# Expert rows through device memory by indexed DMA in place of one-hot matmuls

## The diff under test

The tokens' normalised rows are written to device memory (`x_rows`). VectorE works out, for each token and each of its two experts, its row in the list of an expert and its row among the products. GpSimd's indexed DMA scatters the token numbers to `slot_list`, reads that back as `slot_u`, and then fetches the rows of each round from `x_rows` by it; eight transposes put them where the gather matmuls put them before. The products of a round are stored to `products` by a DMA, and once seven experts are stored, each token's two rows are fetched back by indexed DMA and GpSimd multiplies them by the gates and adds them to `xs`, in the last round. Rows of the last expert read zeros there; its products still go through the one-hot matmul, as round 0's gather does. `add_products`, the spreading matmuls of rounds 0 to 7, the per-round turned `sel` and the last additions of `acc` are gone.

```diff
@@ -483,8 +500,12 @@
                 link(ins)
                 nc.gpsimd.tensor_tensor(im, im, st_t[j % 2][:], ALU.add).then_inc(rotated, 1)
 
+            nc.gpsimd.memset(zeros[:], 0.0).then_inc(zeros_set, 1)
             pool.wait_ge(params_in, 16)
             load_params(0)
+            pool.wait_ge(zeros_set, 1)
+            pool.dma_start(products[CAP * E:CAP * E + CAP, :], zeros[:]).then_inc(zeros_out, 16)
+            pool.dma_start(slot_list.rearrange("(p j) o -> p (j o)", p=P), zeros[:, 0:JOBS].bitcast(mybir.dt.uint32)).then_inc(zeros_out, 16)
             nc.gpsimd.memset(kz[:], 0.0).then_inc(kz_zero, 1)
             make_matrices(0)
             load_gate(gate_m, b_ada[0, G_M * D:(G_M + 1) * D], gbias_in)
...
@@ -512,6 +533,69 @@
             pool.wait_ge(x_updated, 6)
             load_gate(gate_m, final_g, fg_in)
 
+            pool.wait_ge(normed, 2 * 3 + TT)
+            pool.dma_start(x_rows.rearrange("(t p) d -> p t d", p=P), xn[:]).then_inc(x_rows_out, 16)
+            pool.wait_ge(zeros_out, 32)
+            pool.wait_ge(rows_known, 1)
+            for t in range(TT):
+                for c in range(2):
+                    nc.gpsimd.indirect_dma_start(
+                        slot_list, bass.IndirectOffsetOnAxis(ap=list_u[:, t, c:c + 1], axis=0),
+                        token_u[:, t:t + 1], None).then_inc(listed, 16)
+            pool.wait_ge(listed, 64)
+            pool.dma_start(slot_u[:], slot_list.rearrange("(s j) o -> s (j o)", s=CAP)).then_inc(slots_in, 16)
+            pool.wait_ge(slots_in, 16)
+            pool.wait_ge(x_rows_out, 16)
+            routed_more = pool.value_load(over[0:1, 0:1], min_val=0, max_val=1)
+
+            def fetch(job):
+
+                pool.wait_ge(gathered, 2 * job)
+                col = min(job, JOBS - 1)
+                nc.gpsimd.indirect_dma_start(
+                    xg[:], None, x_rows, bass.IndirectOffsetOnAxis(ap=slot_u[:, col:col + 1], axis=0)).then_inc(rows_in, 16)
+
+            def store(job, dst):
+
+                pool.wait_ge(y_out, 2 * (job + 1))
+                pool.dma_start(dst[CAP * job:CAP * job + CAP, :], y_sb[:]).then_inc(y_stored, 16)
+
+            def own_rows(jobs, src):
+
+                pool.wait_ge(y_stored, 16 * jobs)
+                for t in range(TT):
+                    for c, dst in ((0, acc), (1, xn)):
+                        nc.gpsimd.indirect_dma_start(
+                            dst[:, t, :], None, src,
+                            bass.IndirectOffsetOnAxis(ap=row_u[:, t, c:c + 1], axis=0)).then_inc(own_in, 16)
+                pool.wait_ge(own_in, 16 * 2 * TT)
+                G = nc.gpsimd.tensor_tensor
+                link = chain(pool, own_step)
+                for t in range(TT):
+                    G(acc[:, t, :], acc[:, t, :], g1[:, t:t + 1].to_broadcast([P, D]), ALU.mult)
+                    link(G(xn[:, t, :], xn[:, t, :], g2[:, t:t + 1].to_broadcast([P, D]), ALU.mult))
+                    link(G(acc[:, t, :], acc[:, t, :], xn[:, t, :], ALU.add))
+                    link(G(acc[:, t, :], acc[:, t, :], gate_f1[:], ALU.mult))
+                    ins = G(xs[:, t, :], xs[:, t, :], acc[:, t, :], ALU.add)
+                ins.then_inc(combined, 1)
+
+            store(0, products)
+            fetch(1)
+            for job in range(1, E):
+                store(job, products)
+                fetch(job + 1)
+            with pool.If(routed_more > 0):
+                pool.wait_ge(y_stored, 16 * E)
+                pool.dma_start(products_all[0:CAP * E, :], products[0:CAP * E, :]).then_inc(moved, 16)
+                pool.dma_start(products_all[CAP * JOBS:, :], products[CAP * E:, :]).then_inc(moved, 16)
+                pool.wait_ge(moved, 32)
+                for job in range(E, JOBS):
+                    store(job, products_all)
+                    fetch(job + 1)
+                own_rows(JOBS, products_all)
+            with pool.Else():
+                own_rows(E, products)
+
 
         @block.scalar
         def _(act):
...
@@ -668,10 +753,16 @@
                     act.wait_ge(hg_mod, 2 * job + h + 1)
                     nc.scalar.copy(hg_hi[:, 4 * h:4 * h + 4, :], hg[:, 4 * h:4 * h + 4, :]).then_inc(hg_high, 1)
 
-            def products_out(job):
+            def turn_last():
+
+                act.wait_ge(sel_turned, 1)
+                nc.scalar.copy(selT[:].rearrange("p t n -> p (t n)"), ps[:, 4, 0:T]).then_inc(selT_ready, 1)
+
+            def products_out(job, first=False):
 
                 act.wait_ge(e_free, U0 + UPJ * job + SPLITS)
-                act.wait_ge(scattered, 2 * job)
+                if not first:
+                    act.wait_ge(y_stored, 16 * job)
                 for h in range(2):
                     nc.scalar.copy(y_sb[:, 512 * h:512 * h + 512], ps[:, 6 + h, :]).then_inc(y_out, 1)
 
...
@@ -687,11 +778,9 @@
                     if k == 1:
                         if first:
                             gathered_high(0)
+                            turn_last()
                             act.wait_ge(zeroed, 1)
-                        products_out(job)
-                    if k == 6:
-                        act.wait_ge(sel_turned, job + 1)
-                        nc.scalar.copy(selT[:].rearrange("p t n -> p (t n)"), ps[:, 4, 0:T]).then_inc(selT_ready, 1)
+                        products_out(job, first)
                     g = (k - 5) // 4
                     if (k - 5) % 4 == 0 and 0 <= g < FG:
                         act.wait_ge(e_free, U0 + UPJ * job + SPLITS + 2 * (4 * g + 4))
...
@@ -1056,11 +1147,26 @@
             dve.wait_ge(routed, 1)
             more = dve.value_load(over[0:1, 0:1], min_val=0, max_val=1)
 
-            def choose(job):
+            def choose(job, dst):
 
                 for t in range(TT):
-                    TS(sel[:, t, :], iota, rank[:, t, bass.ds(job, 1)], chosen[:, t, bass.ds(job, 1)],
+                    TS(dst[:, t, :], iota, rank[:, t, job:job + 1], chosen[:, t, job:job + 1],
                        ALU.is_equal, ALU.mult).then_inc(sel_made, 1)
+
+            def find_rows():
+
+                for c, oh in ((0, oh1), (1, oh2)):
+                    link(TTo(ohg[:], oh[:], rank[:, :, 0:E], ALU.mult))
+                    link(V.tensor_reduce(row_f[:, :, c], ohg[:], AX, ALU.add))
+                link(TS(over_cap[:], row_f[:], float(CAP), None, ALU.is_ge))
+                link(STT(row_f[:], over_cap[:], -float(CAP), row_f[:], ALU.mult, ALU.add))
+                link(STT(over_cap[:], over_cap[:], float(E), idx_f[:, :, 0:2], ALU.mult, ALU.add))
+                link(STT(list_f[:], row_f[:], float(JOBS), over_cap[:], ALU.mult, ALU.add))
+                V.tensor_copy(list_u[:], list_f[:])
+                link(STT(row_f[:], over_cap[:], float(CAP), row_f[:], ALU.mult, ALU.add))
+                link(TS(row_f[:], row_f[:], float(CAP), None, ALU.add))
+                V.tensor_copy(row_u[:], row_f[:])
+                V.tensor_copy(token_u[:], const("token")).then_inc(rows_known, 1)
 
             def gathered_mod(job):
 
...
@@ -1077,17 +1183,9 @@
                     TTo(hg_lo[:, 4 * h:4 * h + 4, :], hg[:, 4 * h:4 * h + 4, :],
                         hg_hi[:, 4 * h:4 * h + 4, :].bitcast(F32), ALU.subtract).then_inc(hg_ready, 1)
 
-            def add_products(job):
-
-                dve.wait_ge(added, 4 * job)
-                for t in range(TT):
-                    dve.wait_ge(scattered, 2 * job + t + 1)
-                    for h in range(2):
-                        part = slice(512 * h, 512 * h + 512)
-                        STT(acc[:, t, part], ps[:, (4, 5, 1, 3)[2 * t + h], :], gate_of[:, t, bass.ds(job, 1)],
-                            acc[:, t, part], ALU.mult, ALU.add).then_inc(added, 1)
-
-            choose(0)
+            choose(0, sel)
+            choose(E - 1, sel_last)
+            find_rows()
 
             def dve_one(job, first=False):
                 for k in range(PER_JOB):
...
@@ -1101,12 +1199,7 @@
                         gathered_mod(0)
                         gathered_low(0)
 
-                        link(V.memset(selT[:], 0.0))
-                        link(V.memset(ps[:, 6:8, :], 0.0))
-                        V.memset(acc[:], 0.0).then_inc(zeroed, 1)
-                        dve.wait_ge(zeroed, 1)
-                    if k == 3:
-                        add_products(job)
+                        V.memset(ps[:, 6:8, :], 0.0).then_inc(zeroed, 1)
                     g = (k - 5) // 4
                     if (k - 5) % 4 == 0 and 0 <= g < FG:
                         dve.wait_ge(e_silu, FG * job + g + 1)
...
@@ -1117,9 +1210,6 @@
                         hi = eT_hi[:, 4 * g:4 * g + 4, :].rearrange("p f n -> p (f n)").bitcast(F32)
                         TTo(eT_lo[:, 4 * g:4 * g + 4, :].rearrange("p f n -> p (f n)"), ps[:, 4 + g % 2, :], hi,
                             ALU.subtract).then_inc(eT_ready, 1)
-                    if k == 31:
-                        dve.wait_ge(sel_turned, job + 1)
```

(80 more changed lines are left out.)

## The program it belongs to

```python
top_vals, top_idx = lax.top_k(hf @ w_router, 2)
gates = jax.nn.softmax(top_vals, axis=-1)
# every chosen (token, expert) pair, tokens of one expert packed in blocks of 128 rows
def expert_block(args):
    xb, e = args
    return (jax.nn.silu(xb @ w_gate[e]) * (xb @ w_up[e])) @ w_down[e]   # 1024 -> 3584 -> 1024
ys = ys_buf.reshape(R, d)[dest] * w_sorted[:, None]
out = jnp.zeros((T, d), hf.dtype).at[tok].add(ys)
x = x + g_f * out
return rms_norm(x, final_norm_g)
```

## Baseline

| | before |
|---|---|
| time, median of 3 runs | 1673.96 us (1672.46 to 1674.6) |
| the profiled execution: time, span | 1676.31 us, 1674.5 us |
| busy: TensorE, its weight loads, VectorE, ScalarE, GpSimd | 1552.2, 1240.0, 1373.8, 937.2, 257.4 us |
| chain that ended last: TensorE, VectorE | 79%, 15% |
| gather for round 1 begins, gather for the idle round behind the last begins | 750.88 us, 1634.42 us: seven rounds of 126.2 us |
| window 780 to 880 us: TensorE, VectorE, ScalarE busy | 100.00, 93.49, 77.12 us |
| the same window: granted clock, DMA share, rate | 1.00, 1.00, 365 GB/s |
| window 755 to 760 and 760 to 765 us: VectorE busy, rate | 2.75 us, 295 GB/s and 5.00 us, 220 GB/s |
| four transposes of 128x128 (line 1490) | 0.58 to 0.60 us |

### Its profile

How to read it: one execution, slowest core, us unless ns; L and a number is a source line. 1 busy time by engine, 2 the same in 40 slices (tenths; PEclk the granted TensorE clock), 3 DMA queues, 4 the chain that set the end, 5 groups by cost and what they waited for, 6 DMA issues and landing times.

```text
span 1674.5 us, 22079 instructions
## 1 busy us (share of the span) xinstructions
PE 1552.2 (93%) x7674; PEld 1240.0 (74%) x7674; DVE 1373.8 (82%) x1503; ACT 937.2 (56%) x1065; POOL 257.4 (15%) x186
## 2 busy tenths in 40 slices
PE   4797979999987788999999999999999999999996
PEld 0676569887666656887887887887887887887885
DVE  7998557544479747998998998998998998998997
ACT  2011243333310214876876886886886886886884
POOL 5476079002147300000000000000000000000000
PEclk9898989999988887999999999999999999999999
DMA  9373369786811134999998998998998998998991
GB/s 361 116 249 130 98 226 301 253 288 248 305 51 51 51 113 150 361 369 317 370 367 310 369 370 307 370 368 310 367 370 309 367 369 310 367 371 309 368 370 56
DMA packets 217686, 465.17 MB, mean 278 GB/s; under 512 B 7328, under 2 KB 40224, under 8 KB 217632
## 3 DMA queue, kind: packets, MB, share of 16 engines
q1 hardware_dynamic: 216336, 460.39, 77.3%
q0 software_dynamic: 1008, 3.67, 0.6%
q10 hardware_dynamic: 288, 0.42, 0.1%
HBM read 463.40 MB, written 1.05 MB: 277 GB/s over the span
## 4 chain that ended last, share of the span: by engine, by line
PE 79%; DVE 15%; issue 3%; ACT 2%; POOL 1%; DMA 0%; DVEq 0%; ACTq 0%; POOLq 0%
PE ps L1454 12%; PE ps L1456 12%; PE ps L1455 12%; PE ps L1469 5%; PE ps L1471 5%; PE ps L1470 5%; PE ps L1294 3%; DVE xn L875 2%; PE ps L1361 2%; PE ps L1365 2%; PE ps L1363 2%; PE ps L1420 2%; PE ps L1164 2%; PE ps L1430 2%; PE ps L1220 2%
## 5 line engine op out<-in xcount | busy, mean ns | idle before, releaser
L1098 DVE TENSOR_TENSOR w_lo<-ring,w_hi 128x1024 fp32r<-128x1024 f32 x672 | 807.9, 1223 | 84.8 <-ACT w_hi L685 51.5
L685 ACT CAST w_hi<-ring 128x1024 fp32r<-128x1024 f32 x672 | 706.6, 1055 | 233.6 <-PE ps L1456 136.8
L1454 PE MATMUL ps<-w_hi,hg_hi 128*128 128x512 f32 x896 | 357.6, 399 | 3.2 <-DVE hg_lo L1077 2.1
L1456 PE MATMUL ps<-w_lo,hg_hi 128*128 128x512 f32 x896 | 350.0, 391 | 0.0
L1455 PE MATMUL ps<-w_hi,hg_lo 128*128 128x512 f32 x896 | 349.6, 390 | 0.0
L1454 PEld LDWEIGHTS ps<-w_hi,hg_hi 128*128 128x128 f32 x896 | 168.6, 188 | 39.0 <-issue 4.0
L1456 PEld LDWEIGHTS ps<-w_lo,hg_hi 128*128 128x128 f32 x896 | 168.6, 188 | 36.0
L1455 PEld LDWEIGHTS ps<-w_hi,hg_lo 128*128 128x128 f32 x896 | 168.9, 188 | 35.5 <-issue 1.9
L1469 PE MATMUL ps<-w_hi,eT_hi 128*128 128x512 f32 x448 | 178.4, 398 | 5.4 <-DVE w_lo L1098 5.3
L1471 PE MATMUL ps<-w_lo,eT_hi 128*128 128x512 f32 x448 | 174.7, 390 | 0.0
L1470 PE MATMUL ps<-w_hi,eT_lo 128*128 128x512 f32 x448 | 174.6, 390 | 0.0
(11 more groups left out here) (256 smaller groups left out, 1943.4 us busy)
## 6 DMA issues: line engine op xcount, KB each, us to landing
ring<-moe_gate_dram SPq DMA_DIRECT2D x112, 1024.0 KB, 5.2
ring<-moe_up_dram SPq DMA_DIRECT2D x112, 1024.0 KB, 5.3
ring<-moe_down_dram SPq DMA_DIRECT2D x112, 1024.0 KB, 5.0
ring<-w_ada_dram SPq DMA_DIRECT2D x48, 1024.0 KB, 8.1
ring<-w_gate_dram SPq DMA_DIRECT2D x11, 1024.0 KB, 8.4
ring<-w_up_dram SPq DMA_DIRECT2D x11, 1024.0 KB, 5.6
ring<-w_down_dram SPq DMA_DIRECT2D x11, 1024.0 KB, 9.8
ring<-w_in_dram SPq DMA_DIRECT2D x10, 1024.0 KB, 9.8
```

Of the source, the lines that this page charges most:

```text
L685: nc.scalar.copy(w_hi[(U0 + u) % SPLITS][:], ring[:, n % SLOTS, UNIT * (u % 2):UNIT * (u % 2) + UNIT]).then_inc(e_high, 1)
L1098: TTo(w_lo[(U0 + u) % SPLITS][:], ring[:, n % SLOTS, UNIT * (u % 2):UNIT * (u % 2) + UNIT], w_hi[(U0 + u) % SPLITS][:].bitcast(F32), ALU.s ...
L1454: M(bank, hg_hi[:, kk, :], hi[:, part], start=(kk == 0), stop=False)
L1456: ins = M(bank, hg_hi[:, kk, :], lo[:, part], start=False, stop=(kk == KC - 1))
```

## Measured

Run time went down by 2.3%.

The changed kernel takes 1634.79 us, the median of four runs (1633.56 to 1640.9), against 1674.28 us before (median of four). The ratio is 0.9767, with a 95% interval of 0.9749 to 0.9785: 39.5 us faster. The profiled execution of after has a span of 1633.6 us, 40.9 us under the 1674.5 us of before.

What follows compares the result with a forecast made beforehand. TensorE was taken to set the pace of the expert rounds, the DMA engines close behind at 365 GB/s. Terms of -51 + 8 + 2 + 18 = -23 us gave 1651 us, range 1631 to 1672 us.

Steps and rivals of the forecast that it cites:

- The matmuls removed: Expert rounds, TensorE: gather made transposes, scatter and two small transposes gone, saving 6.4 us a round, about 51 us in eight.
- The new traffic: Expert rounds, DMA: one fetch and one store of 0.5 MB a round cost 1 us a round, 8 us in all.
- The start: Ahead of the first round: eleven small VectorE operations and a second selection add about 2 us.
- The combination: Last round: GpSimd's ten operations and VectorE wait for each other, adding 18 us.
- the forecast's own rule: Last round: the cost is GpSimd's work, about 25 us, less VectorE's slack, some 5 us; put at 18 us.
- The rival of the forecast: Expert rounds: DMA stays at 365 GB/s, 123.5 us a round; kernel 1682 us; chance of over 0.2% slower 0.09.

## Looking back

### Why the prediction was right in its direction and too small

The forecast was 1651 us, or 23 us faster; 39.5 us were measured. The main cause of the gain is work taken from TensorE, which sets the pace of the expert rounds: a round went from 126.2 to 119.8 us, and TensorE's busy time in it from 125.5 to 119.2 us. With the gather matmuls put back into the changed kernel, a round took 122.5 us and the kernel 1657.1 us; with the spreading matmuls cut out of the kernel before, a round took 123.5 us and the kernel 1654.1 us. With VectorE's additions cut out instead, the kernel before took 1672.65 us, a ratio of 0.9997 (0.9988 to 1.0007): VectorE's lighter load gave nothing.

- The matmuls removed were put at 6.4 us a round and 51 us in all. Seven rounds gained 6.4 us each. Behind the last turning the transposes in place of the gather gave 2.7 us, and round 0, whose gather stays, some 3.7 us (6.4 us less the gather's 2.7 us): 51.2 us. This term was right.
- The new traffic was put at 1 us a round, 8 us in all. This step failed: no cost was measured. With fetch and store of a round cut to 8 columns, rounds took the same 119.8 us and the kernel 1635.15 us, and with three further stores a round, at 391 GB/s, a middle round still took 119.8 us. The forecast took 365 GB/s, at a DMA share of 1.00, as close to a limit. It was also not the mean of a round, which was 349 GB/s before and 376 GB/s after. The rate was what the ring asked for. In a round of before, SyncE, which issues the loads, waited 101.6 of 126.2 us for VectorE to be done with a slot, and 97.0 of 119.9 us in one of after:

```profile
SPq L372 <- DVE w_lo L1098: 101.6, 42, 5.7
```

```profile
SPq L389 <- DVE w_lo L1196: 97.0, 43, 4.3
```

  The loads of the gate columns landed 5.2 us after their issue in the kernel before, and a load of 1 MB takes 2.9 us of 365 GB/s, so that under two were under way. Had the DMA engines been the limit, all seven slots would have been waiting, and a load would have landed after some 20 us. That is what was seen in one place, in the last round of the kernel with three further stores: at 401 GB/s a load landed after 20.2 us, and ScalarE waited for it.
- The start was put at 2 us more, for eleven small operations and a second selection on VectorE. This step failed too. There were thirteen operations, and with the selection they ran from 634.5 to 637.3 us, while TensorE's first gather ran from 634.6 to 640.6 us, so that they cost nothing: the first expert matmul began 8.3 us after the gather's first, and 8.4 us before.
- A small gain in round 0 was unforeseen: VectorE no longer clears `selT` and `acc` ahead of TensorE's third unit of work (the third half slot of weights). In the kernel before TensorE waited there, and in none of the traces of the changed kernel or those made from it:

```profile
651.18 0.50 PE L1454 MATMUL ps<-w_hi,hg_hi 128*128 128x512 f32 x1 [1.08 <-DVE w_lo L1098]
```

  Round 0 fell from 113.7 to 107.3 us in the profiled execution, and to 108.8 us in those of the four kernels that were made from the changed one. In all of them TensorE had gathered for some 6 us and then waited for 2 us. In the first the granted clock was 1.00 from the round's first expert matmul on (642.9 to 646.0 us); in the latter, as in the kernel before, it was 0.51 over the first 3.1 us, which is the level of 1.2 GHz. So 4.9 us of the 6.4 us belong to the change: 3.7 us for the matmuls and 1.2 us for the clearing.
- The combination was put at 18 us, from about 25 us of GpSimd's work less 5 us of VectorE's slack, which makes 20 and not 18. It measured 16.0 us, 135.8 against 119.8 us, and without GpSimd's arithmetic the last round was 119.8 us and the kernel 1623.1 us. That the two engines wait for each other was right. That the sizes came so close is in part luck: GpSimd's ten operations were listed at 30.0 us, and VectorE's slack in a round was 7.4 us (112.4 us busy in 119.8), so the forecast's own rule gives 22.6 us. The rule was off because GpSimd's listed time holds its waits for VectorE, which went on at a lower pace: from 1506 to 1537 us it made some 11 subtractions where it made 23 without the combination, and 12 of 1.22 us are 14.6 us. The two went in step: TensorE's units began at 1512.22, 1515.55 and 1518.88 us, each behind one subtraction, and GpSimd's operations at 1511.16, 1514.49 and 1517.81 us. By the Trainium skill, the page "SBUF — State Buffer", section "SBUF: two separate sides", VectorE with two SBUF inputs and a GpSimd instruction that reads SBUF share one pair of ports as a lock, where the later of the two waits for the whole instruction. The traces agree. Beside GpSimd a subtraction was listed at 2.86 us, alone at 1.22 us. In the kernel with three further stores GpSimd's product that began while VectorE stood idle took 1.88 us (the same operation beside VectorE's subtractions 2.87 us), and the subtraction listed from 1517.60 us ended at 1520.13 us, 1.1 us behind that product. ScalarE's roundings took 1.05 us in the same stretch, as everywhere.
- The 2.5 us gained ahead of the first gather belong to no step, nor do 1.5 us of round 0, where the clock rose sooner. In the eight profiled executions that gather began between 633.8 and 638.4 us, with the two extremes in a kernel of before's form and one of after's, so the difference says nothing of the change. Of the 3.2 us behind the last turning, 0.5 us lie behind the last expert matmul; what made them was not tested.

Together: -51.2 for the matmuls, -1.2 for the clearing, -0.5 at the end, +16.0 for the combination and -4.0 of the single execution make -40.9 us, which is the difference of the profiled spans. Against the forecast the 8 us for the traffic and the 2 us for the start are the terms that were wrong, and the combination was 2 us too large. The rival of the forecast, DMA engines that stay at 365 GB/s and a kernel of 1682 us, fell with the rate of 376 GB/s.

### What to carry to other kernels

Here work taken from the engine that set the pace came back one to one, and the DMA transfers in its place were free while the loads landed well within the slots' time (9.4 and 13.3 us of some 19 us). Read this from the time between issue and landing, not from the share of the DMA engines, which was 0.97 to 1.03 over the middle rounds of all these kernels and 1.04 where the ring ran dry. What is moved to an idle GpSimd is not free beside a busy VectorE: 30.0 us of listed GpSimd work in the last round made the kernel 16 us longer. Whether it costs less where VectorE has more slack was not tried here.

### What the runs showed of the hardware

One core took 391 GB/s over a whole round of 120 us, read and written together, and TensorE did not slow. At 401 GB/s over 32 us, in the last round of the same kernel, the weights came too late. By the Trainium skill, the page "DMA: Bandwidth & Descriptors", section "Bandwidth", about 358 GB/s is what each of two cores on one memory stack gets, and 425 GB/s were reached with one core alone, in a transfer of 16 MB. These runs, with one core at work, lie between the two.

VectorE's busy time is no sign of progress where GpSimd works beside it: in the 31 us of the combination it was listed as busy for 30.89 us and made some 11 subtractions, where it made 23 with the combination left out.
